# Two-layer gated-attention and pooling trunk on eight cores: first-layer loads issued in another order, input scaling partly on ScalarE, sample key masks built in four steps

## The diff under test

1. The first pooling group's weights are issued ahead of the constants and inputs instead of after input tile 3; groups 1 and 2 and the attention weights also move to other places, and input tiles 4 to 11 now wait for a weight load to land, four of those waits being on loads of pooling groups.
2. Pooling groups are woven in another order with the input tiles.
3. The scratch of `build_wst` is `uw0`/`uw1` instead of `sptok`, the place of the sample pooling state.
4. For input tiles 4 to 16 of the first layer the scaling runs on ScalarE instead of VectorE; one copy of `alpha` (32 partitions) also goes to ScalarE, in every chunk of both layers.
5. The 16 masked key copies are built four at a time, ahead of each sample batch.
6. The scheduler's cost of a transfer is bytes over 230 instead of bytes over 200.

```diff
@@ def dma
-                         cost=nb / 200.0)
+                         cost=nb / 230.0)
@@ def build_wst
-            ks = ["ob_sA", "ob_sB", "ob_sptok"]
-            wf = sptok[:, 0:512]
-            rr = sptok[:, 512:1024]
+            ks = ["ob_sA", "ob_sB", "ob_uw0", "ob_uw1"]
+            wf = uw[0][0][:, 0:512]
+            rr = uw[1][0][:, 0:512]
@@ def stage_d
-                    xdma[t] = dma(h_ap[:, :], xp[(t - 1) * 128:t * 128, :], r=[], w=hk)
+                    xdma[t] = dma(h_ap[:, :], xp[(t - 1) * 128:t * 128, :], r=[], w=hk,
+                                  after=xafter.get(t, ()) if l < 0 else ())
...
-                ts("dve", x_ap[0:n, :], h_ap[0:n, :], rs, r=hk + hm + [sk], w=xk)
+                if l < 0 and t >= 4:
+                    act(x_ap[0:n, :], h_ap[0:n, :], AF.Copy, r=hk + hm + [sk], w=xk, scale=rs)
+                else:
+                    ts("dve", x_ap[0:n, :], h_ap[0:n, :], rs, r=hk + hm + [sk], w=xk)
@@ def alpha
-            cp("dve", ast[96:128, 0:N], ar1[96:128, 0:N], r=["ar1", "ast"], w=["ast"])
+            cp("act", ast[96:128, 0:N], ar1[96:128, 0:N], r=["ar1", "ast"], w=["ast"])
@@ def sample_batch
-            if j == 0:
-                tt("pool", V(kdm[0:NM, :], NSS, 128), kd0[0:NM, :].unsqueeze(1).to_broadcast([NM, NSS, 128]),
-                   rowm[0:NM, 0:16].unsqueeze(2).to_broadcast([NM, NSS, 128]), ALU.mult, r=kd0_k + ["inv"], w=kdm_k)
+            km = kdm[0:NM, 512 * j:512 * j + 512]
+            kmk = kdm_k[4 * j:4 * j + 4]
+            tt("pool", V(km, 4, 128), kd0[0:NM, :].unsqueeze(1).to_broadcast([NM, 4, 128]),
+               rowm[0:NM, 4 * j:4 * j + 4].unsqueeze(2).to_broadcast([NM, 4, 128]), ALU.mult, r=kd0_k + ["inv"], w=kmk)
@@ first layer
                 wal = load_al(0)
+                wb = [load_b(0, 0)]
                 consts()
                 for t in CHT[0][0:3]:
                     run(stage_d(-1, t, None))
                 build_wst(0, "dve")
                 run(stage_d(-1, 3, None))
                 pool_pre(0)
-                wb = [load_b(0, 0, after=[xdma[3]])]
-                wpw = wload(0, WP_PW, 512, 4, after=[xdma[3]])
-                weave(al_(0) + b_((0, 0)), d_tiles(-1, 1, None))
-                wb.append(load_b(0, 1, after=[xdma[6]]))
+                wb.append(load_b(0, 1, after=[xdma[2]]))
+                wpw = wload(0, WP_PW, 512, 4, after=[xdma[2]])
+                xafter.update({4: [wdma[1]], 5: [wdma[1]], 6: [wdma[1]], 7: [wdma[2]], 8: [wdma[2]], 9: [wdma[2]]})
+                weave(al_(0) + b_((0, 0), (0, 1)), d_tiles(-1, 1, None))
                 wb.append(load_b(0, 2, after=[xdma[6]]))
-                weave(al_(1) + b_((1, 0), (0, 1), (1, 1)), d_tiles(-1, 2, None)[0:2])
+                weave(al_(1) + b_((1, 0), (1, 1), (0, 2), (1, 2)), d_tiles(-1, 2, None))
                 wb.append(load_b(0, 3, after=[xdma[8]]))
-                wh = load_h(0, 0, after=[xdma[8]])
-                weave(b_((0, 2), (1, 2)), d_tiles(-1, 2, None)[2:])
+                xafter.update({10: [wdma[5]], 11: [wdma[5]]})
                 weave(al_(2) + b_((2, 0), (2, 1), (2, 2), (0, 3), (1, 3), (2, 3)), d_tiles(-1, 3, None))
+                wh = load_h(0, 0, after=[xdma[12]])
```

More of the change, by code:

```diff
@@ L652, in yp_blk @@
             return YP[:, o:o + C_LEN[c]]
+        wdma = []
         def wload(l, src, width, at, cells=0, after=()):
@@ L659, in wload @@
             ap = RG[:, at * 512:(at + n_) * 512]
-            dma(ap[:, 0:width], wpk[l][:, src:src + width], r=[], w=ks, eng="pool", after=after,
-                max_dma_last_dim=4096)
+            wdma.append(dma(ap[:, 0:width], wpk[l][:, src:src + width], r=[], w=ks, eng="pool", after=after,
+                            max_dma_last_dim=4096))
             return ap, ks
@@ L718, in build_nc @@
         xdma = {}
+        xafter = {}
         def stage_d(l, t, wo):
@@ L1079, in sample_batch @@
                     mm(bp[:, jj * 256:(jj + 1) * 256], kdm[0:NM, s * 128:(s + 1) * 128], v0[0:NM, :], True, True,
-                       r=kdm_k + v0_k, w=[bpk])
+                       r=kmk + v0_k, w=[bpk])
                 for jj in range(2):
```

## What the kernel has to compute

```python
def run_layer(h, prompt, S0, buf, norm_g, w_in, w_alpha, b_alpha, gla_gain, w_a,
              pool_w, pool_scale, w_b, b_merge, w_out):
    xn = rmsnorm(h, norm_g)
    z = xn @ w_in
    q, k, v, ga, u, gb, alow, mg = jnp.split(z, IN_OFFSETS, axis=-1)
    ...
    la = jax.nn.log_sigmoid(alow @ w_alpha + b_alpha) / GATE_TAU
    ...
    if prompt:   # gla_chunk_step per chunk: S_new = exp(bC) * S + kd^T v
        o, S_new = ...
        y_pool = pool_mix(u, 0, 0, pool_w, pool_scale)
    else:
        o, S_new = gla_scan(q, k, v, la, S0, L)
        ...
    ya = (norm(o) * gla_gain * silu(ga)) @ w_a
    yb = (y_pool * silu(gb)) @ w_b
    s_a, s_b = sigmoid(mg + b_merge) split
    return h + (s_a * ya + s_b * yb) @ w_out, S_new, buf_new
```

## The kernel as it stood

| | |
|---|---|
| time, median of 3 runs | 1240.41 us (1240.02 to 1241.66) |
| the profiled execution | 1240.96 us; its slowest core's span 1239.1 us |
| spans of the eight cores | 1231.7 to 1239.1 us |
| busy TensorE | 1159.9 us (94% of the span) |
| busy VectorE | 709.3 us (57%) |
| busy ScalarE | 554.7 us (45%) |
| busy GpSimd | 463.7 us (37%) |

### Profiler output for the unedited kernel

How to read it: one execution, slowest core, us unless ns; L and a number is a source line. 1 busy time by engine, 2 the same in 40 slices (tenths; PEclk the granted TensorE clock), 3 DMA queues, 4 the chain that set the end, 5 groups by cost and what they waited for, 6 DMA issues and landing times.

```text
span 1239.1 us, 22649 instructions; the slowest of 8 cores (1231.7 to 1239.1 us)
## 1 busy us (share of the span) xinstructions
PE 1159.9 (94%) x7554; PEld 694.3 (56%) x7616; DVE 709.3 (57%) x1278; ACT 554.7 (45%) x1255; POOL 463.7 (37%) x730
## 2 busy tenths in 40 slices
PE   2778889999999999999999899999999999999997
PEld 1434446677676555555545555676767655555543
DVE  6478867767675222237676876676777422223555
ACT  3555455665664222222653644656656422222222
POOL 3268655333333222221236666433342222222221
PEclk9789899999999999999999999999999999999999
DMA  9711037252429113114364513725242813211544
GB/s 238 150 52 39 18 67 174 77 137 77 112 69 189 31 30 64 19 29 154 133 165 135 103 38 84 145 66 131 69 103 86 190 30 58 37 18 26 179 160 156
DMA packets 68591, 118.90 MB, mean 96 GB/s; under 512 B 4188, under 2 KB 46556, under 8 KB 68442
## 3 DMA queue, kind: packets, MB, share of 16 engines
q1 hardware_dynamic: 48570, 81.46, 20.2%
q0 software_dynamic: 19904, 35.98, 18.8%
HBM read 117.89 MB, written 36.24 MB: 124 GB/s over the span
## 4 chain that ended last, share of the span: by engine, by line
PE 82%; DVE 7%; issue 4%; ACT 3%; POOL 2%; DMA 2%; SPq 0%; DVEq 0%; POOLq 0%; ACTq 0%
PE bank L551 79%; PE bank L556 3%; DVE sb_X L598 1%; DVE sb_OT L591 1%; DVE sb_MB L804 1%; DMA sb_Y<-xp 1%; DMA sb_RG<-wpk 1%; DVE sb_Y L585 1%; POOL sb_OT L579 1%; ACT sb_Y L570 1%; DVE sb_XN L579 1%; ACT sb_MB L570 1%; DVE sb_X L591 1%; DVE sb_Y L591 1%; ACT sb_OT L570 1%
## 5 line engine op out<-in xcount | busy, mean ns | idle before, releaser
L551 PE MATMUL bank<-sb_XN,sb_RG 128*128 128x384 bf16 (+2 forms) x3244 | 662.8, 348 | 15.7 <-DVE sb_OT L591 4.8
L551 PEld LDWEIGHTS bank<-sb_XN,sb_RG 128*128 128x128 bf16 x3280 | 318.5, 99 | 256.5 <-issue 18.1
L591 DVE SCALAR_TENSOR_TENSOR sb_X<-sb_X,bank 128x384 f32<-128x384 f32 (+2 forms) x240 | 141.1, 595 | 266.2 <-PE bank L551 238.1
L570 ACT ACTIVATE sb_X<-bank,sb_halfc 128x384 f32<-128x384 f32 (+2 forms) x160 | 98.1, 614 | 257.6 <-PE bank L551 222.5
L570 ACT ACTIVATE sb_X<-bank 128x256 bf16<-128x256 f32 (+6 forms) x328 | 146.3, 463 | 107.9 <-PE bank L551 94.4
L579 POOL TENSOR_TENSOR sb_MB<-sb_X 128x384 bf16<-128x384 f32 (+2 forms) x80 | 88.6, 1108 | 193.4 <-DVE sb_X L591 193.0
L551 PE MATMUL bank<-sb_RG,sb_XN 128*128 128x256 bf16 (+1 forms) x1088 | 146.5, 274 | 2.5 <-DVE sb_OT L591 2.5
L551 PE MATMUL bank<-sb_OT,sb_RG 128*128 128x384 bf16 (+2 forms) x677 | 142.5, 344 | 3.6 <-DVE sb_OT L591 3.4
L570 ACT ACTIVATE sb_Y<-sb_Y 128x1024 bf16<-128x1024 f32 (+1 forms) x79 | 83.3, 1055 | 116.8 <-DVE sb_Y L591 106.2
L579 POOL TENSOR_TENSOR sb_OT<-sb_OT 128x398 f32<-128x398 f32 (+12 forms) x122 | 109.2, 895 | 35.4 <-ACT sb_OT L570 16.8
L551 PE MATMUL bank<-sb_RG,sb_MB 128*128 128x512 bf16 (+1 forms) x523 | 121.5, 379 | 1.0
(11 more groups left out here) (93 smaller groups left out, 1211.6 us busy)
## 6 DMA issues: line engine op xcount, KB each, us to landing
sb_RG<-wpk POOLq DMA_DIRECT2D x40, 512.0 KB, 7.4
sb_Y<-sgla SPq DMA_DIRECT2D x32, 512.0 KB, 3.9
nsg_s<-sb_Y SPq DMA_DIRECT2D x32, 512.0 KB, 3.0
sb_Y<-xp SPq DMA_DIRECT2D x28, 512.0 KB, 4.7
sb_RG<-wpk POOLq DMA_DIRECT2D x16, 896.0 KB, 10.6
H<-sb_Y SPq DMA_DIRECT2D x16, 512.0 KB, 3.7
sb_Y<-H SPq DMA_DIRECT2D x16, 512.0 KB, 3.7
y_p<-sb_Y SPq DMA_DIRECT2D x16, 512.0 KB, 2.6
```

The costliest lines, as they stand in the source:

```text
L551: return S.add("pe", lambda e: e.matmul(out, lhsT=lhsT, rhs=rhs, start=start, stop=stop, skip_group_check=sgc), r=r, w=w, cost=c, lat=300. ...
L570: return S.add("act", lambda e: e.activation(out=out, in_=in_, func=func, **kw), r=r, w=w, cost=c, lat=150.0, tset=tset)
L591: return S.add("dve", lambda e: e.scalar_tensor_tensor(out=out, in0=in0, scalar=scalar, in1=in1, op0=op0, op1=op1), r=r, w=w, cost=ecost(" ...
```

## Measured

Run time went down by 1.3%.

The changed kernel takes 1225.05 us (median of 4 runs) against 1240.47 us before (median of 4): 15.4 us less, a ratio of 0.9874 with a 95% interval of 0.9854 to 0.9893. One of the four runs took 1332.1 us, with the cores of one die at a granted clock of 0.89 to 0.91, and is left out of the ratio.

A forecast was written before the change was run, and what follows sets the result against it. TensorE was taken to bound the kernel almost everywhere, the change acting mostly where it does not. 4 + 2 - 1 + 0.5 = 5.5 us, about 1 us returning as waits: 4.5 us, 1236.0 us, range 1230.0 to 1242.0 us.

The forecast's parts named there:

- masked key copies in four steps: Masks in four steps spread 3.7 us of GpSimd over four batches, with the same work; counted as 0.5 us gained.
- Order of the loads: At the start, TensorE gets pooling projections between input tiles; 4 us net taken back of 17.1 us of waits.
- the first arrival: TensorE's one wait at the start, 11.0 of the 17.1 us on scaled input tiles, expected rather to grow.
- Scaling and one copy of the gates moved to ScalarE: Thirteen tile scalings leave VectorE, 12.5 us less there; only 2 us counted, as GpSimd stays the next limit.
- 1 us taken back: The longer ScalarE queue was expected to cost 1 us.
- The strongest way to a slower end: Tiles 4 to 9 wait for weight loads, ScalarE scales them late; the stage ends 4 us later, at 1244.5 us.

## Review

### Why the prediction was right in direction and wrong in size

The change made the kernel 15.4 us faster (ratio 0.9874, 0.9854 to 0.9893); 4.5 us were forecast, in a range that ended at 1230.0 us.

- **Main cause, and the step that failed.** The prediction said of the masked key copies in four steps that "their work is the same, and I count 0.5 us"; it placed the gain in the first stage, where the inputs load. The work on GpSimd was indeed the same or more (33.7 us instead of 29.5), but it was not GpSimd's time that mattered. One operation of 3.6 us held VectorE: beside each of the eight masks one VectorE operation with its operands in SBUF stood until the mask ended, six times the 0.29 us cast of the attention state that TensorE's next product waits for. In parts of 1.03 us the hold is short. With only the masks split in the kernel before and every other instruction in its old place, the time was 0.9886 of before (0.9866 to 0.9905), some 14 us less. With only the masks merged again in the changed kernel it was 0.9980 of before (0.9968 to 0.9991), so that about 13 of the 15.4 us were gone. When only the masks are split, TensorE, ScalarE and VectorE run the same instructions in the same order, and the gaps between the starts of TensorE's weight loads shrink by 13.3 us at the eight masks and by nothing of that size elsewhere.
- **That it is the hold on VectorE and not GpSimd's own queue** is shown, for six of the eight heads, by the run in which only the eight casts of a head's first state read PSUM instead of SBUF, with the long masks in place: under the same mask the cast took 0.42 us instead of 1.95, and the gaps of TensorE behind six of them shrank by 9.0 us. It gave 4.6 us in the end, since products then waited longer for the PSUM bank. In the two other heads it is read from the traces: in the first, four scans on VectorE took 4.43 us instead of 7.00 when the masks were split, which is the 2.57 us that TensorE's gap lost. The Trainium skill states this lock in SBUF — State Buffer, "Who interferes with whom", with both kinds of operation that were held here, and the trace agrees: the held cast ends 0.16 us behind the mask.
- **Order of the loads: 4 us forecast, none found.** TensorE's waits on scaled input tiles in the first 60 us grew from 17.1 to 30.3 us, and its 400th weight load starts at 115.2 us (115.1 before, median core). The prediction had seen that the saturated DMA engines set this stage and that the first arrival would be later. It had not seen that with the new order and waits the DMA engines would stand idle: their busy share from 40 to 50 us was 0.01 instead of 1.07, and 1.07 again when only the loads, the scratch and the scheduler's rate were put back in the changed kernel. Those three alone, in the kernel before, gave 0.9985 (0.9961 to 1.0009).
- **Scaling and one copy of the gates moved to ScalarE: 2 us forecast, 1 us taken back.** Alone, in the old order, the moves gave 4.8 us (0.9961, 0.9945 to 0.9977); the median core is 4.6 us ahead at the 1000th weight load and 2.6 us at the last. In the full change, everything but the masks together is worth 2.5 us, so this gain was not kept whole. VectorE's load from 120 to 140 us did fall, from 18.3 to 14.2 us.
- **The spread of the cores was not in the sum at all.** The median core gained 12 us and the slowest 16.0. Before, the spans ran from 1231.7 to 1239.1 us, after from 1221.9 to 1223.1. About 1.6 us of that spread is the clock: the two slowest cores before, and only they, were at TensorE's lower level for a part of 720 to 730 us (0.83 granted instead of 1.00). Such a stretch between 710 and 725 us stands in none of the three kernels with split masks that were run. With the long masks it stands on one core of eight with the masks merged again, on five with the moves to ScalarE alone and on seven with the loads alone, but on none with the cast from PSUM, where the masks were long too. So it goes with the long masks without being set by them alone, and no run separates it: it stays an observation.
- **The strongest way to a slower end**, tiles late behind weight loads and slow on ScalarE, did occur in part (TensorE was busy 4.0 us instead of 8.0 in the first 30 us) and was made up by the 400th weight load.

What stays open is how much of the remaining 2.5 us belongs to each part, because an edit also moves the scheduler's order: the change without its loads, scratch and scheduler rate took 0.9923 of before, not less than the masks alone in the old order at 0.9886.

### What to carry to other kernels

Price a long GpSimd operation by what VectorE has to issue while it runs, not by its own time or the engine's share: look in the timeline for VectorE operations that take several times their median and end with a GpSimd one. If such an operation is on TensorE's path, cut the GpSimd work into parts as short as the wait that can be borne. Or let a held copy or cast read its source from PSUM, and count what it costs to keep the bank longer (here 4.4 of 9.0 us). In a program that is ordered by a scheduler, test one part of a change with the order of everything else kept, or the run measures the new order too.

### What the runs showed of the hardware

- A 128x256 cast from float32 to bfloat16 takes 0.29 us from SBUF (median of 128) and took 2.52 us when issued 1.2 us into a 3.60 us GpSimd operation. From PSUM it took 0.41 to 0.43 us in all eight heads, under a mask operation or outside one.
- VectorE operations with one operand in SBUF and one in PSUM ran at their usual time under the same GpSimd operation (128x464 in 0.63 us at 280.92); one with two SBUF inputs took 3.93 us instead of 0.55, and one of the scans, which have two SBUF inputs, 4.30 us instead of 0.93.
- Sixteen 80x128 masks cost GpSimd 3.60 us in one operation and four times 1.03 us in four, about 0.5 us more in sum.
